# Pooling block of a two-block transformer on one Trainium2 core: output products as three split products, group results out of PSUM in two parts on VectorE

**Profiler page.** How to read it: one execution, slowest core, us unless ns; L and a number is a source line. 1 busy time by engine, 2 the same in 40 slices (tenths; PEclk the granted TensorE clock), 3 DMA queues, 4 the chain that set the end, 5 groups by cost and what they waited for, 6 DMA issues and landing times.

```text
span 2924.0 us, 50973 instructions
## 1 busy us (share of the span) xinstructions
PE 2859.7 (98%) x19572; PEld 2456.0 (84%) x19580; DVE 2053.6 (70%) x3913; ACT 1135.9 (39%) x1787; POOL 80.5 (3%) x96
## 2 busy tenths in 40 slices
PE   9999999999999999999999999999999999999997
PEld 7886998886996679998999999876999999999986
DVE  4766884766774559997666666774999766666667
ACT  2513552422553432344444444431223444444443
POOL 0022000022000000000000000000000000000000
PEclk9999999999999999999999999999999999999999
DMA  5205883304883234425555555653442455555564
GB/s 199 102 17 210 311 314 118 121 25 156 325 326 113 72 115 159 146 76 189 184 180 182 186 186 184 237 198 130 164 152 79 175 186 185 180 182 185 186 228 154
DMA packets 79282, 498.31 MB, mean 170 GB/s; under 512 B 9264, under 2 KB 13744, under 8 KB 22320
## 3 DMA queue, kind: packets, MB, share of 16 engines
q1 hardware_dynamic: 70080, 477.76, 45.2%
q10 hardware_dynamic: 9072, 18.72, 1.8%
HBM read 485.96 MB, written 10.49 MB: 170 GB/s over the span
## 4 chain that ended last, share of the span: by engine, by line
PE 94%; DVE 3%; issue 1%; ACT 1%; POOL 1%; DMA 0%; DVEq 0%; ACTq 0%; SPq 0%; POOLq 0%
PE bank L861 24%; PE bank L873 24%; PE bank L900 7%; PE bank L2066 5%; PE bank L536 5%; PE bank L1877 4%; PE bank L2104 4%; PE bank L2113 4%; PE bank L686 2%; PE bank L739 2%; PE bank L1920 1%; PE bank L2046 1%; PE bank L2155 1%; PE bank L1865 1%; PE bank L615 1%
## 5 line engine op out<-in xcount | busy, mean ns | idle before, releaser
L873 PE MATMUL bank<-peer_pass_high,peer_pass_hidden 128*128 128x512 f32 x1472 | 495.5, 398 | 0.0
L861 PE MATMUL bank<-peer_pass_high,ring_r 128*128 128x256 f32 x1456 | 416.1, 286 | 0.0
L861 PE MATMUL bank<-peer_pass_high 128*128 128x256 f32 x1456 | 413.6, 284 | 0.0
L861 PE MATMUL bank<-hT_r,peer_pass_high 128*128 128x256 f32 x1456 | 411.1, 282 | 0.0
L965 DVE TENSOR_TENSOR ring_r<-ring,peer_pass_high 128x1024 fp32r<-128x1024 f32 x184 | 225.5, 1225 | 219.3 <-ACT peer_pass_high L1554 219.3
L873 PEld LDWEIGHTS bank<-peer_pass_high,peer_pass_hidden 128*128 128x128 f32 x1472 | 278.1, 189 | 58.8
L1554 ACT ACTIVATE peer_pass_high<-ring 128x1024 fp32r<-128x1024 f32 x184 | 195.3, 1062 | 301.7 <-DMA ring<-in_experts 300.9
L873 PE MATMUL bank<-ring_r,peer_pass_hidden 128*128 128x512 f32 x736 | 292.8, 398 | 0.0
L861 PEld LDWEIGHTS bank<-peer_pass_high 128*128 128x128 f32 x1456 | 276.8, 190 | 9.1 <-DVE ring_r L965 0.2
L861 PEld LDWEIGHTS bank<-hT_r,peer_pass_high 128*128 128x128 f32 x1456 | 277.2, 190 | 7.7
L861 PEld LDWEIGHTS bank<-peer_pass_high,ring_r 128*128 128x128 f32 x1456 | 276.7, 190 | 0.0
(11 more groups left out here) (400 smaller groups left out, 5586.7 us busy)
## 6 DMA issues: line engine op xcount, KB each, us to landing
ring<-in_experts SPq DMA_DIRECT2D x256, 1024.0 KB, 4.8
ring<-in_w SPq DMA_DIRECT2D x137, 1024.0 KB, 4.8
sb<-in_w_mod SPq DMA_DIRECT2D x48, 1024.0 KB, 6.7
sb<-spill SPq DMA_DIRECT2D x36, 256.0 KB, 5.0
spill<-sb ACTq DMA_DIRECT2D x10, 512.0 KB, 6.7
sb<-in_ln ACTq DMA_DIRECT2D x8, 512.0 KB, 4.8
spill<-sb ACTq DMA_DIRECT2D x32, 128.0 KB, 1.8
sb<-in_post ACTq DMA_DIRECT2D x4, 512.0 KB, 4.4
```

What stands on the lines that cost most here:

```text
L861: m = pe.matmul(ps[u][:, 0:S], w, h[:, kt, :], start=(kt, i) == (0, 0), stop=(kt, i) == (KT - 1, 2))
L873: m = pe.matmul(ps[4 + 2 * tb + half][:, :], g[:, t], w, start=False, stop=False, skip_group_check=True)
```

**Timings so far.**

| | us |
|---|---|
| runs (median; lowest to highest of 3) | 2923.15; 2919.05 to 2929.44 |
| the profiled execution | 2925.78 |
| its span, first to last instruction | 2924.0 |
| PE busy in the span | 2859.7 |
| mean granted TensorE clock | 0.991 |

**Computes.**

```
POOL_WINDOWS = (2, 4, 8, 16)

def _centred_mean_minus_self(x, window):
    ...
    tot = jnp.take(cs, hi, axis=1) - jnp.take(cs, lo, axis=1)      # cs: running sum over tokens
    return (tot / cnt - xf).astype(x.dtype)

def _pool_mixer(h, w_in, w_grp, scale, w_out):
    zg = (h @ w_in).reshape(b, l, N_POOL_GROUPS, POOL_GROUP_DIM)
    pooled = jnp.stack([_centred_mean_minus_self(zg[:, :, g], POOL_WINDOWS[g]) for g in range(N_POOL_GROUPS)], axis=2)
    y = jnp.einsum('blgc,gcd->blgd', pooled, w_grp).reshape(b, l, D_MODEL) * scale
    return y @ w_out
...
    x = _post_norm(x, y, g1, ln_g[i, 0], ln_b[i, 0])
    x = _post_norm(x, _peer(x * (1.0 + sc2) + sh2, *pw), g2, ln_g[i, 1], ln_b[i, 1])
```

**Change tried.** The output products become split products as in the attention block. ACT makes the high parts of slots 5 to 8, VectorE the low parts; four free areas hold the high parts. The results of all four group products leave PSUM on VectorE, each in two parts: the scaled value rounded to fp32r (pool_out), and the rest (into hT_r). VectorE's list holds the results of groups 0 and 1 behind the running sums of groups 1 and 2, the low part of slot 5 behind those, and the results of groups 2 and 3 and the other low parts behind the sums of group 3. ACT's list holds the high parts of slots 5 and 6 behind its copies of z 2 and z 3, and those of slots 7 and 8 after that, ahead of the gate's loads and copies. PE's order of products is not changed.

```
 def pool_jobs():
-    j += [(("gp", i), both(i)) for i in range(4)]
+    j += [(("gp", i), "dve") for i in range(4)]
...
 def pe_pool(k, pe):
     J.evac(pe, ("g", 1))
-    pe_out(k, pe, "pool", 5, k.hT)
+    pe_out_three(k, pe, "pool", 5, lambda kt: (k.pool_out[:, kt, :], k.hT_r[:, kt, :]), k.pool_high, POOL_LOW)
...
 def dve_pool(k, v, sd):
+    def take_group(g):
+        b = J.take(v, "dve", ("gp", g))
+        for dt in range(2):
+            src, col = k.psum[b][:, dt * S:(dt + 1) * S], k.vec2[:, Y_PS + 2 * g + dt:Y_PS + 2 * g + dt + 1]
+            sd.done(v.tensor_scalar(k.pool_out[:, 2 * g + dt, :], src, col, None, ALU.mult))
+        for dt in range(2):
+            src, col = k.psum[b][:, dt * S:(dt + 1) * S], k.vec2[:, Y_PS + 2 * g + dt:Y_PS + 2 * g + dt + 1]
+            sd.settle(1 - dt)
+            m = v.scalar_tensor_tensor(k.hT_r[:, 2 * g + dt, :], src, col, k.pool_out[:, 2 * g + dt, :].bitcast(F32), ALU.mult, ALU.subtract)
+            sd.done(m) if dt == 0 else m.then_inc(J.read["dve"], 1)
     for g, w in enumerate(WINDOWS):
...
         v.tensor_tensor(k.pooled[:, 2 * g:2 * g + 2, :], k.pooled[:, 2 * g:2 * g + 2, :], k.zp[:, 2 * g:2 * g + 2, 8:8 + S],
                         ALU.subtract).then_inc(k.pooled_ready, 1)
-    for g in (1, 3):
-        b = J.take(v, "dve", ("gp", g))
-        for dt in range(2):
-            m = v.tensor_scalar(k.hT[:, 2 * g + dt, :], k.psum[b][:, dt * S:(dt + 1) * S],
-                                k.vec2[:, Y_PS + 2 * g + dt:Y_PS + 2 * g + dt + 1], None, ALU.mult)
-        m.then_inc(J.read["dve"], 1)
+        if 0 < g < 3:
+            take_group(g - 1)
+        if g == 2:
+            w_low(k, v, "pool", 5, k.pool_high, POOL_HIGH + 1)
+    for g in (2, 3):
+        take_group(g)
+    for i in range(1, 4):
+        w_low(k, v, "pool", 5 + i, k.pool_high, POOL_HIGH + i + 1)
     dve_post_norm(k, v, sd, J, 2, k.y2_acc, 2)
...
 def act_pool(k, a, sa):
     for i in range(4):
         b = J.take(a, "act", ("z", i))
         a.activation(k.zp[:, 2 * i:2 * i + 2, 8:8 + S], shaped(k.psum[b][:, :], 2, S), ACT.Copy).then_inc(J.read["act"], 1)
-    for g in (0, 2):
-        b = J.take(a, "act", ("gp", g))
-        for dt in range(2):
-            m = a.activation(k.hT[:, 2 * g + dt, :], k.psum[b][:, dt * S:(dt + 1) * S], ACT.Copy,
-                             scale=k.vec2[:, Y_PS + 2 * g + dt:Y_PS + 2 * g + dt + 1])
-        m.then_inc(J.read["act"], 1)
+        if i > 1:
+            act_w_high(k, a, "pool", 3 + i, k.pool_high)
+    for i in (7, 8):
+        act_w_high(k, a, "pool", i, k.pool_high)
     act_gate_row(k, a, J, 2)
```

More of the change, by code:

```diff
@@ L1714 @@
 MLA_SPLITS = 7
+POOL_SPLITS = 4
 def both(i):
@@ L1811, in plan_memory2 @@
     k.pos, k.pa_, k.pb_ = (r.take(TB, PH, TOPK).bitcast(U32) for _ in range(3))
+    k.keys_at = r.off
     k.keys = r.take(SLOT)
@@ L1830, in plan_memory2 @@
     k.inv_count = q.take(len(WINDOWS), S)
+    k.pool_out = shaped(high("pool_out", q.off, KT * S), KT, S)
+    k.pool_high = {5: high("pool_high0", q.off + KT * S, SLOT), 6: high("pool_high1", q.off + KT * S + SLOT, SLOT)}
+    k.pool_high[7] = high("pool_high2", k.keys_at + SLOT, SLOT)
+    k.pool_high[8] = high("pool_high3", k.keys_at + 2 * SLOT, SLOT)
+    assert q.off + KT * S + 2 * SLOT <= k.keys_at
 def pe_transpose(k, pe, J, key, src, it=None, ready=None, at=None, warm=False):
@@ L1854, in pe_row @@
         pe.matmul(k.psum[b][:, :], k.c["ones"], k.diag[:, 4 * i:4 * i + 4, :], start=True, stop=True).then_inc(J.filled, 1)
[L1857 to L1870, removed]
 def pe_three(pe, out, left, right, start, stop):
@@ L2378, in query_split @@
 def query_split(l, i):
-    return MLA_SPLITS + l * len(SPLIT_QUERIES) + i - SPLIT_QUERIES[0] + 1
+    return MLA_SPLITS + l * (len(SPLIT_QUERIES) + POOL_SPLITS) + i - SPLIT_QUERIES[0] + 1
+POOL_HIGH = MLA_SPLITS + len(SPLIT_QUERIES)
+POOL_LOW = POOL_HIGH + 1
 def dve_query_low(k, v, l, i):
```

**Predicted.** PE (TensorE), busy for 98% of the span, was taken as the bound. The output product starting 18.7 us later, less 4.4 and plus 1.6 within it, gave +15.9 on 2923.15: 2939.0 us, range 2930 to 2945.

**Outcome.** Change in run time: +0.57%.

The changed kernel takes 2940.23 us (median of 6 runs, 2936.11 to 2942.34), the kernel before 2921.9 beside it (6 runs, 2919.05 to 2929.44): ratio 1.0057, 95% interval 1.0046 to 1.0068, so 16.7 us more (13.4 to 19.9). The forecast was 2939.0 and +15.9.

A forecast was written before the change was run, and what follows sets the result against it.

The forecast's parts named there:

- part 1: VectorE's list: the wait for group 0's result ahead of the sums of groups 2 and 3 delays their end, +10.67 us.
- part 2: Group product gp 3 at the lower clock after PE's waits, +1.7 us; group 3's two-part result on VectorE, +0.90 us.
- part 3: ACT's wait for slot 8's load, queued ahead of the gate copies, delays the output product's start, +5.4 us.
- part 4: Output product up to VectorE's first layer-norm instruction: split products -4.4 us, start at the lower clock +1.6 us.
- Behind it nothing changes its own length: Norm, next block's loads and products after the output product only move along, with no PE slack to absorb the delay.
- the first ("not slower"): Rival on VectorE's wait: group results are there when asked for, +3.5 us, 2926.7, inside 0.3%; chance 0.06.
- the second (slot 8 hidden): Rival on ACT's wait for slot 8: its place is released earlier, gate row sets the start, +12.5 us, 2935.6; chance 0.08.
- the third (the clock stays low for long): Rival on the output product: low clock costs 5.1 instead of 1.6 us, +19.4 us, 2942.6; chance 0.10.
- the fourth (the clock does not fall): Rival on gp 3 and the output product: no slow clock in either, +12.6 us, 2935.7; chance 0.06.

The follow-up runs named there:

- e4: Changed kernel with products on zeros put into PE's waits before gp 2, gp 3, the gate rows and the output product; 1.0051 of the kernel before.
- e5: Changed kernel with sums first, ACT making the results' high parts, gate copies ahead of slots 7 and 8, gate rows behind gp 3; 0.9981 of the kernel before.
- e1: Changed kernel with VectorE's list alone altered: all four groups' sums first, then results, then low parts of slots 5 to 8; 1.0019 of the kernel before.
- e2: Changed kernel with ACT's list alone altered: gate loads and copies ahead of the high part of slot 8; 1.0036 of the kernel before.
- e3: Changed kernel with the diffs of e1 and e2 together; 0.9997 of the kernel before.
- e7: Changed kernel with PE's order altered: gp 0 behind z 1, gp 1 behind z 2, low parts of results to a free area; 1.0028 of the kernel before.
- e6: Kernel before with one move: PE makes the gate rows straight behind gp 3, waiting for the group results after them; 1.0001 of the kernel before.

**Why the prediction was right, by its steps.**

In stage time, so free of what shifts ahead of it:

| step | forecast | measured | where |
|---|---|---|---|
| part 1, end of the sums | +10.67 | (2000.39 - 1957.02) - (1993.79 - 1960.76) = +10.34 | after, |
| part 2, gp 3 | +1.72 | 3.54 instead of 2.10 from the sums' end to VectorE's result: +1.44 | after, |
| part 2, last result | +0.90 | 2.04 instead of 1.13 to the clearing product: +0.91 | after, |
| part 3, slot 8 | +5.4 | 7.98 instead of 2.79: +5.19 | after, |
| part 4, output product at the upper clock | -4.4 | 19.85 (e4), 19.83 (e5) instead of 24.40: -4.55 | |
| part 4, its start at the lower clock | +1.6 | 21.26 - 19.85 = +1.41 | after, e4, |
| stage | +15.9 | +14.74 | |
| behind the stage | 0 | -0.70 | below |

The steps add to +14.0 for the whole, within the interval of the runs (13.4 to 19.9). The mechanism held step by step, and its sum was 1.9 us too high by the profiles. That the median of 2940.23 lies only 1.2 us from the forecast is in part luck: the two medians differ by 18.3, the ratio gives 16.7, and what lies ahead of the stage moved its start by up to 8.8 us between profiles.

- **Part 1** was right in kind and 0.3 too dear: a group's result in two parts takes 1.70 us (1986.69 to 1988.39), the lower of my bounds, since an instruction on VectorE starts before the recorded end of the one ahead of it (the scaled values end at 1986.69 + 0.88 = 1987.57, the rest starts at 1987.48). e1 gives the converse: without this wait the stage is 8.07 shorter. That is 3.71 less than 10.34 + 1.44: 2.90 because in e1 three more results stand between the sums and the clearing product, where the changed kernel has them among the sums, and 0.80 because e1's output product, longer at the lower clock, reached the layer norm in 22.06 instead of 21.26.
- **Part 2** had the mechanism (clock 0.56 in gp 3's stretch, 1.84 us of waiting on VectorE) and was 0.3 too dear, because the clock rose again before gp 3 ended (0.50 up to 2002.20, 0.62 from there to 2003.80). The prediction has one misreading here that changes no term: VectorE's result came 1995.89 - 1993.79 = 2.10 after the sums' end, not 2.04; its sum carries the missing 0.06 by itself. e4 gives its share by itself: the wait falls from 1.84 to 0.40.
- **Part 3** held to 0.2 us: 0.22 to the load's issue, 4.82 to ACT's start (2006.19 to 2011.01), 1.91 for the high part. I had it 0.15 too dear at the gate copies, which take 1.07 together when they follow each other, not 2 x 0.61. e2 shows the step by itself: 3.88 instead of 7.98.
- **Part 4** held on both terms, the second with some luck: the other kernels whose output product began at the lower clock took 21.59 (e2), 21.79 (e3), 22.06 (e1) and 22.65 (e7) to the layer norm, so the same start cost 1.4 to 2.8. The rows of the attention block's output carried over to the pooling block's within 0.2 us, and the spacing that the Trainium skill gives ("TensorE: Matmul & The Clock Gate", section "Back-to-back issue gap": 216 ns warm, or about 131 sustained) is not seen here either: e5's product takes 22.37 for 96, so 233 ns.
- **"Behind it nothing changes its own length"** was the one step that failed, by 0.70 us, and with it the premise of part 4 that VectorE's first layer-norm instruction is where the path leads on. The path stays on PE: behind the output product PE fills the time with products on zeros (L500), in the midst of which stand the transposes for the next block (L1843 before, L1852 after). VectorE's last normalising for them, and the pieces of the chain that ended last, before and then after:

```profile
2034.62 0.81 DVE L2212 TENSOR_SCALAR sb<-sb 128x1024 f32<-128x1024 f32 x1 [0.95 <-POOL sb L2749]
```

```profile
2027.62 5.56 PE bank L500 x25
2033.18 0.87 PE bank L1843 x8
2034.06 2.38 PE bank L500 x11
```

```profile
2045.62 0.81 DVE L2205 TENSOR_SCALAR sb<-sb 128x1024 f32<-128x1024 f32 x1 [0.95 <-POOL sb L2758]
```

```profile
2013.95 23.94 PE bank L1870 x96
...
2037.99 5.56 PE bank L500 x25
2043.55 0.87 PE bank L1852 x8
2044.42 2.37 PE bank L500 x11
```

From the end of the output product to the first transposes it is 5.64 before and 5.66 after, and VectorE is ready ahead of PE both times, by 1.01 and by 0.36 us. So the end of the output product sets what follows. It came 27.73 - 24.40 = 3.33 after VectorE's first layer-norm instruction before, and 23.94 - 21.26 = 2.68 after: the rest of the product, which runs on beside VectorE's first half, is in split products and shorter too. That is 0.65 of the 0.70. All seven kernels with the split product (after, e1 to e5, e7) end 899.1 to 899.2 us after the layer norm's start, the two with the plain one (before, e6) 899.8.

Of the rivals, the first ("not slower") hung on gp 0 being there at 1978.5, and e7 shows that this is the point; the second (slot 8 hidden) is out by ACT's bracket; the third (the clock stays low for long) did not happen after, but in e7 it half did (5.27 us); the fourth (the clock does not fall) is out.

What stays open: why the low stretch at the output product's start is 3.08 us in the changed kernel and 5.27 in e7, with e1, e2 and e3 in between. No run set out to tell this.

**What to carry to other kernels.**

Before an instruction that takes another engine's result is moved up in an in-order list, look up in that other engine's list when the result is there: here it was placed beside idle time of VectorE (3.94 us) that ended 8 us before the result could exist, and everything behind it moved. Do the same for an early release: a load that was free because its slot was needed last becomes the path when a preparation of that slot is queued ahead of something needed first. Where a cheaper product is gained by more preparing, divide the preparing between the engines that are free beside the last wait (e5 does this together with an earlier gate, which was worth 1.15 us in the kernel before, e6), and cost each wait of TensorE twice, as its length and as the slower start behind it.

**What the runs showed of the hardware.**

- After a wait of 5.4 us, with PE at work for 2.8 us before it, gp 3 ran at 0.56 of the clock; after further waits the output product ran its first 3.08 us (after) and 5.27 us (e7) at 0.50. Products on zeros in the waits kept it at 1.00 (e4), and in e5, where PE's one wait between the z products and the output product was 0.73 us, it stayed at 1.00.
- The same 128 products of the first network (L739) were busy for 65.7, 59.8 and 58.6 us in three executions with the same instructions ahead of them (the clock of these stretches stands in the section on the result). These 7.1 us are more than the 4.55 that the split product gains up to the layer norm, and a gain of about 1 us (e6) shows only in the stage inside a profile.
